# Order of score, mask and weight-remainder work inside the attention stage of a two-layer hybrid trunk

## What was changed

On VectorE `scores(1)` goes ahead of the compressed branch's mask, `scores(2)` directly behind that mask, and `scores(3)` into the second attention step ahead of the normalisation of the other mixers. On ScalarE `probs(1)` goes ahead of the compressed branch's exponential and `probs(2)` ahead of the copy of the transposed compressed probabilities. On TensorE `scores(3)` moves to just behind the first attention step, in place of three idle-filling products with zero (`keep_warm(3, 7)`); the transposes of the compressed branch and of step 2 move from ahead of step 1's product with values to behind it. The remainder of W_out's unit 1 moves on VectorE from the first attention step to behind the last.

```diff
@@ ScalarE
+                probs(1)
                 act.wait_ge(cs_in, L + 1)
                 nc.scalar.activation(scc[:], scc[:], ACT.Exp).then_inc(cs_exp, 1)
-                probs(1)
                 copy_probs(1)
+                probs(2)
                 act.wait_ge(cT_psum, L + 1)
                 nc.scalar.copy(pcT[:].rearrange("p t q -> p (t q)"), bank[0][:, 0:NT * P]).then_inc(cT_ready, 1)
                 k = 3 * L + 1
-                probs(2)
                 copy_probs(2)
                 probs(3)
                 copy_probs(3)
@@ VectorE
+                scores(1)
                 dve.wait_ge(cs_psum, L + 1)
                 settle(*[tt(scc[:, t], ... C("cmask") ..., ALU.add) for t in range(NT)])
                 link(V.tensor_reduce(mxc[:], scc[:], AX_X, ALU.max))
                 tt(scc[:], scc[:], bc(mxc[:], 3, CP), ALU.subtract).then_inc(cs_in, 1)
-                scores(1)
+                scores(2)
                 dve.wait_ge(cs_exp, L + 1)
@@ VectorE, attend(i)
-                    if i + 2 < 4:
-                        scores(i + 2)
                     if meanwhile is not None:
                         meanwhile()
@@ VectorE
-                attend(0, lambda: rest_unit(dve, wout[1]))
-                attend(1, normalise_others)
+                attend(0)
+
+                def third_scores():
+                    scores(3)
+                    normalise_others()
+
+                attend(1, third_scores)
                 compressed_out()
                 attend(2)
                 split_lo(k, k, Y_ORDER[0:6])
                 attend(3)
+                rest_unit(dve, wout[1])
@@ TensorE, turn_compressed()
                     i.then_inc(cT_psum, 1)
-                    scores(3)
@@ TensorE, attend(i, meanwhile)
-                    if i:
+                    if i % 2:
                         turn_probs(i)
@@ TensorE
                 attend(0, lambda: keep_warm(2, 7))
-                keep_warm(3, 7)
+                scores(3)
                 pe.wait_ge(mix_done, 6 * (L + 1))
-                attend(1, turn_compressed)
-                pe.wait_ge(zero_ready, 1)
+                attend(1, lambda: None)
+                turn_compressed()
+                turn_probs(2)
                 compressed_out()
                 attend(2, lambda: keep_warm(3, 0))
                 keep_warm(4, 0)
```

## What the kernel has to compute

```python
s_c = einsum("bshd,bnd->bhsn", q, kc) * scale           # compressed keys: 15 blocks
p_c = softmax(where(valid_c, s_c, NEG_INF)) * valid_c
o_c = einsum("bhsn,bnd->bshd", p_c, vc)
ss  = einsum("bqhd,bqkd->bhqk", qb, ks) * scale          # selected keys; at 256 tokens every block is chosen
o_s = softmax(where(m_s, ss, NEG_INF)) @ vs
sw  = einsum("bqhd,bkhd->bhqk", qb, kw) * scale          # window keys
o_w = softmax(where(m_w, sw, NEG_INF)) @ vw
o   = gates[..., 0:1] * o_c + gates[..., 1:2] * o_s + gates[..., 2:3] * o_w
y   = rms_norm(stack([o, sgu, pool, conv]))              # one norm for each 256-wide mixer
x   = x + y @ w_out
```

## The kernel as it stood

| | layer 0 | layer 1 |
|---|---|---|
| TensorE starts `scores(1)` (us from the span's start) | 80.36 | 426.22 |
| TensorE starts the product with W_out | 101.72 | 446.31 |
| from one to the other | 21.36 | 20.09 |
| VectorE ends the normalised attention output's second tile | 105.87 | 450.35 |
| TensorE starts to turn that output | 107.28 | 451.86 |

### Profiler output for the unedited kernel

How to read it: one execution, slowest core, us unless ns; L and a number is a source line. 1 busy time by engine, 2 the same in 40 slices (tenths; PEclk the granted TensorE clock), 3 DMA queues, 4 the chain that set the end, 5 groups by cost and what they waited for, 6 DMA issues and landing times.

```text
span 1454.2 us, 19188 instructions
## 1 busy us (share of the span) xinstructions
PE 1429.9 (98%) x6856; PEld 1185.8 (82%) x6856; DVE 1141.7 (79%) x941; ACT 945.4 (65%) x834; POOL 57.6 (4%) x81
## 2 busy tenths in 40 slices
PE   7999999999999999999999999999999999999998
PEld 5878888888878888888888888888888888888886
DVE  4576555556576788898888888889888898888887
ACT  5365343435554677777777777777777777777774
POOL 3021000000010000000000000000000000000000
PEclk9999999999999999999999999999999999999999
DMA  9728665655514599999999999999999999999994
GB/s 365 223 66 261 203 199 177 199 177 170 190 59 139 193 379 366 361 396 373 338 378 380 372 365 395 371 316 401 372 376 385 369 384 325 389 375 359 412 391 153
DMA packets 194939, 440.06 MB, mean 303 GB/s; under 512 B 7241, under 2 KB 9537, under 8 KB 194769
## 3 DMA queue, kind: packets, MB, share of 16 engines
q1 hardware_dynamic: 191088, 426.41, 80.3%
q0 software_dynamic: 3808, 13.08, 3.9%
HBM read 433.17 MB, written 6.29 MB: 302 GB/s over the span
## 4 chain that ended last, share of the span: by engine, by line
PE 97%; DVE 2%; issue 1%; DMA 0%; SPq 0%; ACT 0%; DVEq 0%
PE bank L392 30%; PE bank L394 29%; PE bank L393 29%; PE bank L1587 2%; PE bank L1536 1%; DVE wlo L359 1%; PE bank L1332 1%; PE bank L1361 1%; PE bank L1708 1%; PE bank L1709 1%; PE bank L1452 0%; PE bank L1463 0%; PE bank L1672 0%; PE bank L1399 0%; PE bank L1324 0%
## 5 line engine op out<-in xcount | busy, mean ns | idle before, releaser
L359 DVE TENSOR_TENSOR wlo<-raw,whi 128x2048 fp32r<-128x2048 f32 (+1 forms) x404 | 922.0, 2286 | 212.2 <-ACT whi L354 211.8
L354 ACT ACTIVATE whi<-raw 128x2048 fp32r<-128x2048 f32 (+1 forms) x404 | 773.4, 1915 | 396.9 <-PE bank L394 386.1
L392 PE MATMUL bank<-whi,xTh 128*128 128x512 f32 (+1 forms) x1360 | 535.0, 393 | 4.8 <-issue 3.4
L394 PE MATMUL bank<-whi,xTl 128*128 128x512 f32 (+1 forms) x1360 | 527.7, 388 | 0.0
L393 PE MATMUL bank<-wlo,xTh 128*128 128x512 f32 (+1 forms) x1360 | 526.9, 387 | 0.0
L392 PEld LDWEIGHTS bank<-whi,xTh 128*128 128x128 f32 x1360 | 256.2, 188 | 58.0 <-issue 4.1
L394 PEld LDWEIGHTS bank<-whi,xTl 128*128 128x128 f32 x1360 | 255.9, 188 | 53.6
L393 PEld LDWEIGHTS bank<-wlo,xTh 128*128 128x128 f32 x1360 | 256.5, 189 | 50.0
L392 PE MATMUL bank<-whi,gTh 128*128 128x512 f32 x544 | 212.6, 391 | 0.0
L394 PE MATMUL bank<-whi,gTl 128*128 128x512 f32 x544 | 211.8, 389 | 0.0
L393 PE MATMUL bank<-wlo,gTh 128*128 128x512 f32 x544 | 211.7, 389 | 0.0
(11 more groups left out here) (233 smaller groups left out, 547.5 us busy)
## 6 DMA issues: line engine op xcount, KB each, us to landing
raw<-in_expert_w SPq DMA_DIRECT2D x336, 1024.0 KB, 7.1
raw<-in_ffn_w SPq DMA_DIRECT2D x42, 1024.0 KB, 5.0
raw<-in_w_in SPq DMA_DIRECT2D x16, 1024.0 KB, 5.2
raw<-in_w_out SPq DMA_DIRECT2D x8, 1024.0 KB, 8.6
big<-in_cmp_w POOLq DMA_DIRECT2D x4, 1024.0 KB, 8.9
ct<-in_consts SPq DMA_DIRECT2D x1, 1381.0 KB, 14.7
raw<-in_w_in SPq DMA_DIRECT2D x2, 560.0 KB, 17.8
x<-in_x SPq DMA_DIRECT2D x1, 1024.0 KB, 4.9
```

What stands on the lines that cost most here:

```text
L354: nc.scalar.activation(u.hi[:, 0:n], u.raw[:, 0:n], ACT.Copy).then_inc(s_hi, 1)
L359: nc.vector.tensor_tensor(u.lo[:, 0:n], u.raw[:, 0:n], u.hi[:, 0:n].bitcast(F32), ALU.subtract).then_inc(s_lo, 1)
L392: nc.tensor.matmul(o, xh, wh, start=start, stop=False)
L394: return nc.tensor.matmul(o, xl, wh, start=False, stop=stop)
```

## On the chip

The edit hardly moved the run time (-0.23%).

| | before | changed |
|---|---|---|
| median of 12 timed executions each | 1456.34 us | 1452.68 us (1451.38 to 1454.62) |
| ratio, 95% interval | | 0.9977, 0.9970 to 0.9985 |
| the profiled execution: time, span | 1455.99, 1454.2 us | 1452.59, 1450.7 us |

What follows compares the result with a forecast made beforehand. A chain through VectorE, ScalarE and TensorE was taken to bound the attention stage, about 20 us twice per run; 2 x 1.2 us from the order, 3.7 us off with a full clock, gave 1452.9 us, range 1451.4 to 1455.4.

Steps and rivals of the forecast that it cites:

- likeliest case: Whole program: the new order gives 2 x 1.2 = 2.4 us and TensorE's clock stays full, 3.7 us off in all.
- the step about the clock: TensorE in the attention stage: longest idle time shrinks to about 1.7 us, so a full clock is more likely than not.
- the reason for placing the remainder behind the last step: VectorE ahead of the normalisation: GpSimd's root overlaps W_out's 2.28 us remainder, so it should just fit.
- The terms of the order: Attention stage, twice per run: earlier and later starts on VectorE and TensorE, together about 1.2 us gained per layer.
- The mask of `scores(1)`: VectorE: placed ahead of the compressed mask, it can start about 1.9 us sooner.
- Step 0's product: TensorE's first product with values: waits for the later compressed mask, about 1.4 us.
- The transposes of step 1: TensorE: they gain only about 0.8 us, as the first product with values and scores(3) come ahead.
- `scores(3)` ahead of them: TensorE: scores(3) comes ahead of the transposes of step 1 and takes about 0.8 us.
- Step 1's product: TensorE: starts about 1.3 us sooner, with the copy of the compressed probabilities and scores(3) out of the way.
- The compressed sum: VectorE: comes about 2 us sooner without the 2.28 us remainder ahead; TensorE's own row then binds.
- The turn of the other mixers: TensorE's turn_others, right behind the compressed sum before the change: gains about 1.2 us per layer.
- the premise that what the stage gives goes to the end: Behind the attention stage everything is a full TensorE, so time gained in the stage shortens the whole program.

## Afterwards

### Why the prediction was right in its size, and which of its steps failed

The forecast was 1452.9 us. Its likeliest case took 3.7 us off: 2 x 1.2 us from the new order and 1.3 us from TensorE's clock. The measured median is 1452.68 us against 1456.34 (ratio 0.9977, 0.9970 to 0.9985). The size came out; the step about the clock failed, and so did the reason for placing the remainder behind the last step.

**Main cause: the new order takes 1.1 us out of each attention stage, most of it by the order of the scores.** With extra products with zero in TensorE's gaps, so that the clock stays full in both layers, the attention stage (from `scores(1)` on TensorE to the product with W_out) takes 20.08 and 20.09 us in the old order and 19.00 and 18.99 in the new one, and the two filled kernels lie 2.43 us apart (1455.28 and 1452.85 us, with no overlap between their executions). Two things must be there before TensorE turns the other mixers for W_out: the compressed branch's sum on VectorE, and TensorE's own row, which ends with the transposes of the last step. The new order of the scores moves the start of those transposes from 15.97 to 15.10 us behind `scores(1)`; with the 2.28 us remainder moved as well, the sum ends at 14.22 instead of 16.79. With the scores alone reordered the sum binds: the stage takes 19.3 us, 0.8 less, and the whole kernel 0.9980 (0.9971 to 0.9989) of the time before. With the remainder alone moved the transposes bind: the stage takes 19.85 us, 0.24 less, and the whole kernel 0.9998 (0.9989 to 1.0007), no difference beyond the noise. So the remainder's move is worth 0.2 us per layer by itself and 0.3 us once the scores are reordered.

**The terms of the order held in the main.** The mask of `scores(1)` was to start 1.9 us sooner and did by 2.1. Step 0's product was to come 1.4 us later and came 1.2 later (4.96 against 3.75 us). The transposes of step 1 were to gain 0.8 us and gained 0.6 (7.08 against 7.67); `scores(3)` ahead of them was put at 0.8 us of TensorE and takes 1.06. Step 1's product was to start 1.3 us sooner and did by 1.1 (8.90 against 10.01). The compressed sum was to come 2 us sooner and came 2.6 sooner, and as forecast it then stopped being what binds. The turn of the other mixers was to gain 1.2 us and gained 1.06.

**That the remainder just fits behind the last step held only nearly, and its reason failed.** GpSimd works out the root for the normalisation, and that was to run beside VectorE's remainder. It does not: an operation on one column that takes 0.19 us elsewhere took 1.56 us and ended just behind the remainder. The timeline of GpSimd (POOL), then of VectorE, in layer 1 of the changed kernel:

```profile
446.65 1.56 POOL L508 TENSOR_SCALAR ssy<-ssy 128x1 f32<-128x1 f32 x1 [1.60 <-ACT qk L680]
448.29 0.55 POOL L512 TENSOR_TENSOR rsy<-ssy,ct 128x1 f32<-128x1 f32 x1
```
```profile
445.88 2.28 DVE L359 TENSOR_TENSOR wlo<-raw,whi 128x2048 fp32r<-128x2048 f32 x1
448.08 0.35 DVE L1063 TENSOR_SCALAR xn<-xn,rsy 128x256 f32<-128x256 f32 x1
448.88 0.35 DVE L1063 TENSOR_SCALAR xn<-xn,rsy 128x256 f32<-128x256 f32 x1 [0.46 <-POOL rsy L512]
```

The remainder ends at 448.16, the operation on GpSimd at 448.21; VectorE then waits 0.46 us for the root, and TensorE turns the attention output after 0.28 us of idle time. From the start of the product to its second unit that costs 0.08 us (5.99 us against 5.91), so the miss was cheap. In every profiled kernel with the remainder in the new place the operation took 1.56 us, in every one with it in the old place 0.19. The Trainium skill, SBUF — State Buffer, section "Who interferes with whom", states that a VectorE instruction with two inputs in SBUF contends with a GpSimd instruction that reads SBUF, and that the later one waits for the whole of the other; the trace agrees, with 1.56 us in place of 0.19 and an end 0.05 us behind VectorE's.

**That the clock would more likely than not stay full failed; that the total still came out, by way of a stretch that was not foreseen, is luck.** The low stretch left layer 0, which gave the forecast 1.27 us, but in both profiled executions of the changed kernel it stood in layer 1 instead (granted clock 0.58 and 0.57; the stage took 20.50 and 20.51 us, 1.51 more than layer 0's). With 2.2 us of the order and 1.27 us of layer 0 that alone would have left about 2 us. What made up for it was not foreseen: behind layer 1's stage, from the product with W_out to the experts' first product with a weight, the same two executions took 39.55 and 39.57 us, the kernel before 41.09 and five other profiled executions 41.14 to 41.78. TensorE's clock is low for a part of that stretch in every kernel, and for a shorter one in those two. From 470 to 490 us its mean is 0.91 in both, 0.83 in the kernel before and in both executions of the filled changed kernel, and 0.74 in the other three. These are the lines of the kernel before and of the changed kernel (stretch, busy time of PE, PEld, DVE, ACT and POOL, granted clock, DMA share, GB/s):

```profile
470.00:490.00 20.00, 18.26 (x103) 16.16 (x103) 13.24 (x48) 9.79 (x19) 2.41 (x5) 0.83 0.35 131
470.00:490.00 20.00, 18.44 (x101) 15.99 (x102) 15.15 (x47) 11.82 (x18) 2.39 (x5) 0.91 0.29 107
```

With the gaps filled, the low stretch left layer 1 and the later stretch was long again (41.16 and 41.14 us); run side by side, the changed kernel and its filled version take 1452.46 and 1452.95 us, 0.9973 and 0.9972 of the kernel before. So the premise that what the stage gives goes to the end held for the order and not, in these executions, for the clock: TensorE is not at full speed all the way behind the stage. The 1.3 us for the clock were right in sum by way of another stretch. The stretches of the second profiled execution of the changed kernel against the kernel before sum to -3.60 us: -0.17 ahead of the stages, -2.36 in layer 0 (1.09 order, 1.27 clock), +0.11 between, +0.42 in layer 1 (1.09 order, less 1.51 clock), -1.52 with the router, -0.08 behind.

**The length of TensorE's idle time did not decide it alone.** The reason given for a full clock was that the longest gap shrinks, to about 1.7 us. It did, from 2.09 to 1.48 us. But the clock fell behind 1.48 us in layer 1 of the changed kernel and not behind 1.48 in its layer 0, and behind 2.09 us in layer 0 of the kernel before and not behind 2.09 in its layer 1, nor in either layer with the remainder alone moved. Idle time has a part in it: in the six stages with filled gaps the clock never fell, in three of ten without it did, and in all three the first slow products are those right behind the stage's longest idle time. This is the line of the kernel before, in layer 0 (start, duration, and in brackets the idle time ahead); the same eight transposes take 1.06 us in its layer 1:

```profile
88.04 1.94 PE L1463 MATMUL bank<-ct,big 128*128 128x128 f32 x8 [2.09 <-issue]
```

The Trainium skill, TensorE: Matmul & The Clock Gate, section "What's actually happening", states that the clock has two states, 1.2 and 2.4 GHz, and that how busy the engine was recently sets which; the trace agrees on the levels (0.50 of full clock from 475 to 480 us in the kernel before, 2.04 us against 1.13 for the same eight products of the changed kernel).

**What stays open.** In how many of the timed executions the low stretch stands in layer 0, in layer 1 or in neither, no time without a trace tells. Each timed execution's mean granted clock is known to 0.001. Side by side it averages 0.9957 over 12 executions of the kernel before and 0.9967 over 7 of the changed kernel (0.9960 over 6 of its filled version). As an estimate, 0.001 of 1450 us is 1.5 us, about what the clock was to give. In another set it is 0.9953 for the kernel before (29 executions), 0.9955 and 0.9956 with the remainder alone moved and with the old order filled, and 0.9960 and 0.9961 with the scores alone reordered and with the new order filled. Single executions run from 0.993 to 0.998, so these averages point to less low clock with the new order of the scores in the executions without a trace too, but do not prove it, and why is not shown. That a low stretch in layer 1 goes with a shorter one later is seen in two executions against six, and filling moves both together; why is not shown either.

### What to carry to other kernels

When several chains meet in one wait, write down when each arrives ahead of and behind the change: here moving 2.28 us of VectorE's work off one chain was worth 0.2 us per layer, as the other chain, TensorE's own row, ended close behind it, and 0.3 us once that row had been shortened. Price a gain in TensorE's clock as a spread and not as a gain, since a stretch of full clock won in one stage can be given back in a later one (here 1.5 us won and 1.6 us lost); fill the gaps in both kernels to see what the order itself is worth. Before a long VectorE operation on two SBUF tensors is moved, look at which small GpSimd operation would fall into its time.

### What the runs showed of the hardware that was not expected

A GpSimd operation on 128x1 that takes 0.19 us elsewhere took 1.56 us while VectorE ran a 2.28 us subtraction of two SBUF tensors, and ended 0.05 us behind it. Filling the gaps of the changed kernel's attention stages kept the granted clock at 1.00 there and saved 1.5 us in layer 1, but no time that shows in the median (1452.95 against 1452.46 us): the router's stretch took 1.6 us more. TensorE's clock fell behind an idle time of 1.48 us in one layer and not behind the same idle time in the other layer of the same execution.
